# Dense projections woven into the first block's attentions by one row tile in place of two, with two smaller edits in the second block

**Trace summary.** How to read it: one execution, slowest core, us unless ns; L and a number is a source line. 1 busy time by engine, 2 the same in 40 slices (tenths; PEclk the granted TensorE clock), 3 DMA queues, 4 the chain that set the end, 5 groups by cost and what they waited for, 6 DMA issues and landing times.

```text
span 1918.7 us, 24183 instructions
## 1 busy us (share of the span) xinstructions
PE 1870.8 (98%) x9362; PEld 1534.9 (80%) x9373; DVE 758.2 (40%) x1301; ACT 841.6 (44%) x1648; POOL 663.4 (35%) x278
## 2 busy tenths in 40 slices
PE   9999999999999999999999999999999999999998
PEld 6877777777787777777777888899988878888887
DVE  3445645446444564544635752010144431111011
ACT  4356454554435545555434722333354352223222
POOL 3422333223242233322323554343312524443442
PEclk9999999999999999999999999999999999999999
DMA  4221222113322122211332222222211422233222
GB/s 157 88 67 56 77 72 72 56 56 116 116 85 69 56 77 67 78 55 46 120 132 77 91 96 98 89 84 92 77 34 58 140 81 96 99 99 99 94 94 98
DMA packets 45147, 163.67 MB, mean 85 GB/s; under 512 B 6257, under 2 KB 6641, under 8 KB 44401
## 3 DMA queue, kind: packets, MB, share of 16 engines
q1 hardware_dynamic: 43216, 148.56, 23.2%
q10 hardware_dynamic: 1824, 13.63, 1.9%
HBM read 155.88 MB, written 6.29 MB: 85 GB/s over the span
## 4 chain that ended last, share of the span: by engine, by line
PE 88%; DVE 7%; ACT 3%; issue 1%; DMA 0%; DVEq 0%; ACTq 0%
PE bank L693 13%; PE bank L695 13%; PE bank L694 13%; PE bank L696 11%; PE bank L698 11%; PE bank L697 11%; PE bank L824 3%; PE bank L852 2%; PE bank L785 1%; PE bank L944 1%; PE bank L814 1%; PE bank L945 1%; PE bank L865 1%; DVE y_tok L1605 1%; PE bank L837 1%
## 5 line engine op out<-in xcount | busy, mean ns | idle before, releaser
L676 POOL TENSOR_TENSOR w_hl<-w_raw,w_hl 128x1024 fp32r<-128x1024 f32 x274 | 663.2, 2424 | 1235.0 <-ACT w_hl L1062 1222.4
L1062 ACT ACTIVATE w_hl<-w_raw 128x1024 fp32r<-128x1024 f32 x273 | 286.9, 1059 | 338.4 <-DMA w_raw<-wstream 338.1
L693 PE MATMUL bank<-act_hl,w_hl 128*128 128x512 f32 x1056 | 427.7, 405 | 2.8 <-DVE act_hl L1478 1.6
L695 PE MATMUL bank<-act_hl,w_hl 128*128 128x512 f32 x1056 | 413.5, 392 | 0.0
L694 PE MATMUL bank<-act_hl,w_hl 128*128 128x512 f32 x1056 | 412.4, 390 | 0.0
L696 PE MATMUL bank<-w_hl,act_hl 128*128 128x512 f32 x664 | 263.9, 397 | 0.8 <-DVE act_hl L1478 0.8
L698 PE MATMUL bank<-w_hl,act_hl 128*128 128x512 f32 x664 | 260.5, 392 | 0.0
L697 PE MATMUL bank<-w_hl,act_hl 128*128 128x512 f32 x664 | 260.3, 392 | 0.0
L693 PEld LDWEIGHTS bank<-act_hl,w_hl 128*128 128x128 f32 x1056 | 199.5, 189 | 43.3 <-issue 3.9
L695 PEld LDWEIGHTS bank<-act_hl,w_hl 128*128 128x128 f32 x1056 | 198.7, 188 | 43.4
L694 PEld LDWEIGHTS bank<-act_hl,w_hl 128*128 128x128 f32 x1056 | 199.6, 189 | 39.8 <-issue 2.2
(11 more groups left out here) (265 smaller groups left out, 2624.4 us busy)
## 6 DMA issues: line engine op xcount, KB each, us to landing
w_raw<-wstream SPq DMA_DIRECT2D x274, 512.0 KB, 3.4
x_spill<-x_res ACTq DMA_DIRECT2D x2, 2048.0 KB, 7.1
x_res<-x_spill ACTq DMA_DIRECT2D x2, 2048.0 KB, 8.2
x_res<-x SPq DMA_DIRECT2D x4, 512.0 KB, 5.3
g_post<-post_gains ACTq DMA_DIRECT2D x4, 512.0 KB, 4.0
x_res<-x ACTq DMA_DIRECT2D x1, 2048.0 KB, 7.7
out<-x_res SPq DMA_DIRECT2D x8, 256.0 KB, 2.0
probs<-w_gates ACTq DMA_DIRECT2D x1, 1024.0 KB, 11.0
```

The costliest lines, as they stand in the source:

```text
L676: nc.gpsimd.tensor_tensor(w_hl[:, slot, 1].rearrange("p c n -> p (c n)"), w_raw[:, slot, :], w_hl[:, slot, 0].rearrange("p c n -> p (c n)" ...
L693: pe.matmul(out_ap, wh, ah, start=start, stop=False)
L695: return pe.matmul(out_ap, wl, ah, start=False, stop=stop)
L1062: nc.scalar.activation(w_hl[:, b % RING, 0].rearrange("p c n -> p (c n)"), w_raw[:, b % RING, :], ACT.Copy).then_inc(s_high_done, 1)
```

**Old kernel.**

- time, median of 3 runs: 1921.1 us (1919.08 to 1921.23)
- the profiled execution: 1920.51 us, span 1918.7 us
- TensorE matmul (PE) busy: 1870.8 us, 98%
- TensorE weight load (PEld) busy: 1534.9 us, 80%
- ScalarE (ACT) busy: 841.6 us, 44%
- VectorE (DVE) busy: 758.2 us, 40%
- GpSimd (POOL) busy: 663.4 us, 35%
- PE in the chain that ended last: 88%
- mean granted TensorE clock: 0.997 of full speed

**Computes.**

```python
def hybrid_layer(x, ...):                     # first block, run DEPTH = 2 times, x is 512 x 1024
    h = rms_norm(x, g_pre)
    p = h @ w_in                              # q, k, v, g of three attentions, and ff
    qa, ka, va, ga, qs, ks, vs, gs, qf, kf, vf, gf, ff = jnp.split(p, split_at, axis=-1)
    ...
    ya = merge(diff_attention(qa, ka, heads(va, N_HEADS_DIFF, DIFF_V_DIM), lam, lambda_init, subln))
    ya = ya * jax.nn.silu(ga)
    yb = merge(stick_breaking_attention(heads(qs, ...), heads(ks, ...), heads(vs, ...)))
    yb = yb * jax.nn.silu(gs)
    log_f = jax.nn.log_sigmoid((ff + f_bias).astype(jnp.float32)).transpose(0, 2, 1)
    cum_log_f = jnp.cumsum(log_f, axis=-1)
    yc = merge(forgetting_attention(heads(qf, ...), heads(kf, ...), heads(vf, ...), cum_log_f))
    yc = yc * jax.nn.silu(gf)
    y = jnp.concatenate([ya, yb, yc], axis=-1) @ w_out
    return x + rms_norm(y, g_post)

def second_block(x, positions, ...):          # once
    h = rms_norm_2(x, pre_mix_norm[l])
    proj = h @ w_in[l]
    xr, gr, q, k, v, gates = jnp.split(proj, split_at, axis=-1)
    xr = causal_depthwise_conv(xr, conv_w[l], conv_b[l])      # width 4, along the sequence
    xr = rg_lru(xr, w_rg[l], b_rg[l], w_ig[l], b_ig[l], lru_lambda[l])
    y_lru = (xr * jax.nn.gelu(gr)) @ w_lru_proj[l]
    ...                                                       # dilated attention of 3 groups -> o
    y_attn = o @ w_attn_proj[l]
    g_lru, g_attn = jnp.split(jax.nn.sigmoid(gates), N_BRANCHES, axis=-1)
    mix = (g_lru * y_lru + g_attn * y_attn) @ w_out[l]
    x = x + rms_norm_2(mix, post_mix_norm[l])
    h = rms_norm_2(x, pre_ffn_norm[l])
    f = (silu(h @ w_ffn_gate[l]) * (h @ w_ffn_up[l])) @ w_ffn_down[l]
    return x + rms_norm_2(f, post_ffn_norm[l])
```

**Modification.** All segments of the first block's attentions are cut into pieces of one tile. In the second block, the convolution of a chunk waits for the drain of its own tile, where it had waited for the four of its group, and the first convolution comes ahead of the small operations on `lam8`. The sigmoid table for the last group of gates is loaded after step 17 of the dilated attention, where it had been loaded at that group's drain.

```diff
--- before.py
+++ after.py
@@ -108,16 +108,16 @@
             done = 2 * HEADS_AT[kind][0]
             left = []
             if ki == 0:
-                parts = [(project("g", l, 0) + project("v", l, 1), done)]
+                parts = [(project("g", l, 0) + project("v", l, 1), done, True)]
             elif ki == 1:
-                parts = [(output(l, 0) + project("qk", l, 1, 1), 15), (project("g", l, 1), done)]
+                parts = [(output(l, 0) + project("qk", l, 1, 1), 15, True), (project("g", l, 1), done, True)]
             else:
-                parts = [(project("qk", l, 2, 1), 15), (project("g", l, 2), done)]
+                parts = [(project("qk", l, 2, 1), 15, True), (project("g", l, 2), done, True)]
                 *ahead, block, drain = output(l, 1)
                 left = [block, drain]
             if more:
                 ahead = project("qk", l, ki + 1, 0)
-            parts.append((ahead + (project("v", l, 2) if ki == 1 else []), 2 * ATT_STEPS[kind]) + (() if more else (True,)))
+            parts.append((ahead + (project("v", l, 2) if ki == 1 else []), 2 * ATT_STEPS[kind]) + (True,))
             steps += weave(parts, attention(l, kind))
         steps.append(("xback", l))
         steps += left + tile_by_tile(output(l, len(KINDS) - 1))
@@ -1153,7 +1153,8 @@
                         nc.scalar.activation(mix[:, 4 * g["m"] + j, :], ps[:, :], ACT.Sigmoid).then_inc(done, 1)
                     elif tag == "gate":
                         if j == 0:
-                            act.preload_act_table_set("sigmoid_and_others")
+                            if g["m"] == 0:
+                                act.preload_act_table_set("sigmoid_and_others")
                             act.wait_ge(s_pv_done, values_before(gi))
                         nc.scalar.activation(sig[:, 4 * (1 - g["m"]) + j, :], ps[:, :], ACT.Sigmoid).then_inc(done, 1)
                         if (g["m"], j) == (0, 3):
@@ -1388,6 +1389,8 @@
                             dilated_share(difference_at(n))
                         if rows_at(n) is not None:
                             heads(2, "dil", rows_at(n))
+                        if n == 17:
+                            act.preload_act_table_set("sigmoid_and_others")
                 elif st[0] == "att":
                     _, l, kind, n, part = st
                     if part == 0:
@@ -1771,9 +1774,7 @@
 
             def convolve(c):
 
-                if c % 4 == 0:
-                    for done_tile in group_drained(group("xr", m=c // 4)):
-                        dve.wait_ge(*done_tile)
+                dve.wait_ge(*drained(("dense", group("xr", m=c // 4)["index"], c % 4)))
                 dst = xc[:, c, :]
                 link(nc.vector.tensor_scalar(dst, xpad[:, c, 1:1 + S], cw[:, c, 0:1], cb[:, c:c + 1], ALU.mult, ALU.add))
                 for j in range(1, 3):
@@ -1790,13 +1791,12 @@
             def lru(part, c):
                 if part == "decide":
                     if c == 0:
+                        link(nc.vector.memset(xpad[:, :, 0:PAD], 0.0))
+                        convolve(0)
                         dve.wait_ge(s_lam_log, 1)
-
                         link(nc.vector.tensor_scalar(lam8[:, 2], lam8[:, 0], -1.0, 0.0, ALU.mult, ALU.max))
                         link(nc.vector.tensor_tensor(lam8[:, 2], lam8[:, 2], lam8[:, 1], ALU.add))
                         nc.vector.tensor_scalar(lam8[:, 2], lam8[:, 2], -8.0, None, ALU.mult).then_inc(s_lam8_ready, 1)
-                        link(nc.vector.memset(xpad[:, :, 0:PAD], 0.0))
-                        convolve(0)
                     if c == DC // 2:
                         convolve(c)
                     if c + 1 < DC and c + 1 != DC // 2:
```

**Effect.** The kernel now needs 0.98% more time.

The changed kernel takes 1938.7 us (median of 4 runs, 1937.57 to 1940.31) against 1920.2 us before (now also a median of 4): ratio 1.0098, 95% interval 1.0084 to 1.0111. It is slower by 18.5 us; 1908.5 us was predicted. The ratios in this document are estimated with their intervals and differ slightly from the quotients of the medians, here 1.0096.

A forecast was written before the change was run, and what follows sets the result against it. TensorE's own stream was taken to bound the kernel, with only its 47.9 us idle of 1918.7 winnable. Terms 10.5 + 3 + 2 - 3 = 12.5 us gave 1908.5 us, range 1900 to 1915 us.

The forecast's parts named there:

- The transposes' waits in fox: First block, fox: one-tile pieces in nearly every half step cover transposes' waits for drains; 10.5 of 14.4 us come back.
- The hole in diff: Diff, one step per layer without a piece: one tile covers part of a transpose's 1.56 us wait; 3 us gained.
- The first convolution: Second block, before the first gates: the earlier convolution takes most of the 2.1 us wait; 2 us gained.
- The sigmoid table: Second block, last group of gates: the earlier table load ends no visible wait of TensorE; 0 us.
- The price against it: New short waits where four drains precede an attention's operations, covered by one tile: about six of half a microsecond, 3 us lost.
- The slower way that was named: One-tile pieces too short for drains in fox and elsewhere: some 40 halves wait 0.5 us more, about 1928 us; slower: 0.04.
- The sum: Whole kernel: gains of 10.5, 3 and 2 us less 3 us of new waits make 12.5 us, giving 1908.5 us.

**Why the prediction was wrong.**

The prediction said 1908.5 us, faster; measured were 1938.7 us, slower by 18.5 us. The main cause is that, in the first block's attentions, the drains of finished projection groups moved behind one more half step of attention on ScalarE and VectorE, which work through their lists in order (the trace shows it), so that the next group's first tile found its PSUM bank not yet free. With nothing changed but this place of seven drains a layer, the old two-tile pieces and TensorE's order kept, the kernel took 1978.85 us against 1919.04; with the drains put back, a group's last two tiles together again and all other pieces of one tile, it took 1906.81 us. Point by point:

**The transposes' waits in fox: right mechanism, size too large.** Said: one-tile pieces cover the short drains on which a transpose waits, 10.5 of 14.4 us come back. Measured: 14.4 became 6.5 us, so 7.9 us. Only 3.5 us of them came by the even spread: they are what was left of the gain (14.4 to 10.9 us) where the last two tiles of a group were kept together and its drain put back. The other 4.4 us, two waits of 0.74 and 1.55 us a layer, are covered by a group's last tile, split off from the one before it, and that split is the very thing that moved the drains: in the group with the longer one the next group's first matmul then waited 1.19 us. Six waits of the 18, 1.14 + 0.40 + 1.61 us a layer, lie in fox's last segment (436 to 443 us in layer 0, whose attentions end later than the 430 us given for them), which had one-tile pieces already; 6.3 us of the 14.4 could not come back by this change, and a list of the waits one by one would have told so.

**The hole in diff: the size near, but not by the wait that was named.** Said: a late step without a piece makes a transpose wait 1.56 us a layer, one tile covers most of it, 3 us. That wait hardly changed, 1.56 to 1.48 us. Two shorter ones ahead of it, 0.46 and 0.56 us a layer, went. That is 2.2 us for both layers. The low clock behind the hole, which the prediction saw and gave no term of its own, went too: before, the granted clock was 0.72 from 174 to 180 us and 0.57 from 650 to 654 us; after, it was 1.00 at both places. By estimate that is 6 x 0.28 + 4 x 0.43 = 3.4 us more.

**The first convolution: right on the wait, the clock left out.** Said: moved ahead, it brings 2 of the 2.1 us before the first gates. The wait of 2.13 us is gone, and with it the low clock behind it, some 1.7 us by estimate (granted 0.57 for 4 us before, 1.00 after).

**The sigmoid table: wrong.** Said: its earlier load ends no wait of TensorE, 0. The wait of 1.39 us of a dense matmul for the last gates' drain went once the load stood earlier; the trace of before shows the load of 1.28 us right ahead of that drain. The Trainium skill ("ScalarE: Activation LUTs", section "What ACT_TABLE_LOAD costs") gives about 1283 ns for the load, with which the trace agrees, and about 1380 ns of drain more, 2.66 us in all. Here the next operation began 1.29 us after the load's start and the wait that went was 1.39 us, so of that second part nothing is seen in this place.

**The price against it: this is the step that failed.** Said: new short waits come where four drains in a row stand ahead of an attention's operations, about six times half a microsecond, 3 us. That looked at drains which delay an attention. Such waits exist: with the drains put back, diff has new short ones of 4.4 us in all, 2.1 us of them right behind a group's drain. What cost the time was the reverse, an attention that delays the drains. Per layer the first matmul of the next group waited 3.13, 2.72, 3.82, 1.58 and 1.19 us, 24.9 us in all, and one transpose early in diff, which has three tiles ahead of it where it had four, waited 1.14 us a layer. The slower way that was named, some 40 more waits of half a microsecond, is not what happened either: no half step's drain is too short in fox, and the cost is ten long waits. The prediction compared how much dense work stands between two halves; it did not follow where `weave` puts a step that is no block. That step sits behind the last tile, and splitting the last piece in two moved it by a whole half.

**The clock: left out of the price.** After each of the longer waits TensorE may run on at the low clock. Two stretches of the changed kernel, layer 0 and layer 1, begin behind the same wait of 3.13 us (us, PE busy, granted clock, DMA share, GB/s):

```profile
126.00:132.00 6.00, 5.78 (x14) 0.50 0.02 7
132.00:137.00 5.00, 5.00 (x30) 0.98 0.00 0
```

```profile
614.70:620.00 5.30, 5.25 (x30) 1.00 0.01 3
620.00:626.00 6.00, 6.00 (x38) 1.00 0.26 87
```

At 0.50, which is 1.2 of 2.4 GHz, dense matmuls start 0.42 to 0.43 us apart; at the full clock 0.23 us. The Trainium skill ("TensorE: Matmul & The Clock Gate", sections "What's actually happening" and "Back-to-back issue gap") names these two levels, and its rule for the lower one, columns divided by 1.2, gives 427 ns for 512 columns by estimate. The trace agrees with both, at 0.50 and 0.42 to 0.43 us. Layer 0 came out 14.0 us longer than before and layer 1 9.9 us (landmarks at 489.58 and 503.56 us, 964.23 and 988.14 us), with nearly the same waits in both. Against the kernel before busy time grew by 5.9 us; against the one with the drains put back, 1866.0 us, it is 10.7 us longer, and that is the better measure of what the low clock took here.

**The sum.** The first block lost 23.9 us: with the drains put back it gains 7.9 us, so their place, low clock included, costs 31.8 us. The second block's edits gain 5.8 us by the traces and 5 us when run alone. The kernel with the drains put back gained 12.2 us over the kernel before, close to the 12.5 us that the prediction added up, but by other terms: TensorE's idle time is 47.9 - 39.4 = 8.5 us shorter, of which the transposes give 3.5 in place of 10.5 us, and its busy time is 1870.8 - 1866.0 = 4.8 us shorter, a part that the sum did not have. That nearness is luck.

**What to carry to other kernels.**

When the order of work is made finer, follow every step in the lists, the drains and other markers between the pieces above all: on engines that execute in order a drain that slips behind a dependent operation can hold up the next user of its buffer until that operation's chain is through. Here five of the seven moved drains of a layer did so, and two, whose drain was through in time, cost no such wait. For each buffer that is used again at once, ask what its drain now stands behind, on the engine that does the drain. And sum the waits from a list of single waits with their places, so that those which the change can't reach are left out.

**What the runs showed of the hardware.**

Equal waits were followed by different clocks. After 3.13 us without work TensorE ran at 0.50 from 126 to 132 us in one layer and at 1.00 from 614.7 us on in the other, with the same instructions. With the drains alone moved, ten waits of 1.2 to 5.2 us brought 24.0 us of longer busy time, against 35.4 us of added waiting; so the low clock added some two thirds to what the waits cost. In the changed kernel the two layers differ by some 4 us of loss (14.0 and 9.9 us) with nearly the same waits.

A shorter wait shows both levels too. In the kernel before, waits of 0.46, 0.56 and 1.56 us stood within some 4 us in diff's late steps, and a granted clock of 0.72 and 0.57 followed in the two layers. With the first two gone and the last still 1.48 us, the granted clock stayed at 1.00 in both layers, and so it did with the drains put back.
